# Two-layer hybrid decoder step on one core: experts get 96 slots and share tiles, three tiles for four experts

## The chip, the cores and the metric

The kernel runs on one core of one Trainium2 chip. Its time is the device time of one execution in microseconds (us). Before the change the median of three runs is 2099.64 us (2099.26 to 2105.79).

## The reference

The program is one inference step of a two-layer decoder for 512 prompt tokens and 32 sample tokens, 544 rows of 1024 float32 numbers in all. Each layer normalises its rows, projects them, runs a gated linear recurrence and a differential attention (the sample tokens also over a paged cache), projects back, and then runs a mixture of 16 experts. The change touches the experts alone:

```python
grp = jnp.argmax(lg1, axis=-1)                       # one group of 4
top_v, top_i = lax.top_k(lg2g, TOP_K_IN_GROUP)       # 2 of the 4 experts in it
w2 = jax.nn.softmax(top_v, axis=-1)
...
for e in range(N_EXPERTS):
    h = jax.nn.silu(xt @ w_gate[e]) * (xt @ w_up[e])
    y = y + (h * gates[:, e:e + 1]) @ w_down[e]
```

`w_gate` and `w_up` of an expert are 1024 x 512, `w_down` is 512 x 1024: three arrays of 2048 KB. Every token goes to two experts, so a layer has 1088 pairs of token and expert. The reference's router, run on the reference's inputs, gives these counts for the 16 experts. Layer 0: 62 58 58 68 51 41 60 62 103 82 112 77 72 63 75 44. Layer 1: 64 66 57 65 76 71 53 58 61 53 46 28 132 103 64 91.

## The kernel before, in words

Each engine has one written-out program, and semaphores order them. A layer is: norms and projections (L552 to L621), attention of the prompt beside the last projections, the pages of the cache with the recurrence between them (L653 to L850), the output projection with the second norm and the router's logits (L852 to L877), and then the experts, one after the other.

For the experts, every expert owns 128 slots, which is one tile of 128 rows. DVE turns the router's choice into a slot number for each token and expert (`psel`), and for an expert builds 0/1 matrices that say which token sits in which slot (`sel_build`, L1630, 128 x 640). TensorE multiplies them with a pair (token number, gate), `slot_ids` (L886). POOL gathers the tokens' rows from DRAM by those numbers (L1890). Then per expert TensorE runs, in this order of its loop: `gate_up` of this expert (L910, 2 x 8 products of a 128 x 128 block of tokens with 128 x 512 of the weights), `x_turn` of the next expert (L897, eight transposes), `down` of the previous expert (L931, 2 x 4 products), `slot_ids` of the expert after the next, and `h_turn` (L919, four transposes). A float32 product is two TensorE instructions in the profile, so L910 shows 32 for an expert and L931 16. ACT takes silu and copies results out, DVE multiplies silu, gate and up (L1753), and POOL stores the 128 rows of the result to `y_scratch` (L1835). At the end of a layer POOL gathers for each token its two result rows (L1912), and DVE adds them to the residual (L1799).

An expert with more than 128 tokens gets extra tiles. DVE plans them from the counts (`extra_plan`, L1582 to L1599). After the sixteen experts a loop on all engines runs once for each extra tile, with nothing beside it: ids, gather, transposes, products, store (L1033 to L1055 on TensorE). It waits for each step before the next.

SP loads the weights in the order of a plan into six slots of 4096 columns (2048 KB each), each load waiting until the last use of what its slot held:

```python
for e in range(NE):
    for k in range(3):
        plan.append((("gate", "up", "down")[k], l, e, (2, 3, 4, 5, 0, 1)[(3 * e + k) % 6]))
```

TensorE can also be given a stationary block of only 32 or 64 columns, whose result goes to 32 or 64 partitions of PSUM. The kernel does so for the sample tokens: `sample_chunks` (L582) puts four products of 32 columns into the four groups of 32 partitions. `quad_scores` (L673) and `quad_values` (L712) do the same over the cache, `level` (L819, L822, L825) uses 32 and, for one level, 64 columns.

Of the kernel before, what the change touches and what calls it, by code (L numbers as in the profile page):

```python
# [38 lines left out]
YROWS = NE * P  # L39
# [3 lines left out]
MAXX = 2 * TOK // P  # L43
AT0 = 8

XV = {"sel": 7, "ids": 10, "x": 12, "all": 13}
# [21 lines left out]
def constants():  # L68
# [3 lines left out]
    for i in range(PT):  # L72
# [20 lines left out]
        "ebase": np.broadcast_to(P * np.arange(NE)[None, :], (P, NE)),  # L93
# [27 lines left out]

def weight_plan():
    plan = []
    for l in range(L):
        plan += [("in", l, j, (2, 3, 0, 1)[j % 4]) for j in range(7)]
        plan += [("out", l, n, 1 - n) for n in range(2)]
        for e in range(NE):
            for k in range(3):
                plan.append((("gate", "up", "down")[k], l, e, (2, 3, 4, 5, 0, 1)[(3 * e + k) % 6]))
    where, count = {}, [0] * 6  # L130
# [9 lines left out]
def build(nc, t_in, t_out):  # L140
# [4 lines left out]
    with ctx:  # L145
# [28 lines left out]
        def wslot(s):  # L174
            return w_a[:, 4096 * s:4096 * (s + 1)] if s < 4 else h_a[:, 4096 * (s - 4):4096 * (s - 3)]
# [70 lines left out]
        smalls = sb("smalls", 2148)  # L246
# [61 lines left out]
        tg = small("id_and_gate", (NT, NE, 2))  # L308
        rk = small("y_rows_f", (2, NT))
        rki = small("y_rows", (2, NT), U32)  # L310
        idx = small("slot_tokens", (NE,), U32)
        gate = small("slot_gates", (NE,))

        rx = m_a[:, 5144:5160]
        cntx = shaped(m_a[:, 5096:5144], (3, NE))
        ohx = small("extra_expert", (MAXX, NE))
        ohx2 = shaped(m_a[:, 4968:5096], (MAXX, NE))
# [5 lines left out]
        tgx = small("extra_id_and_gate", (NT, 2))  # L323
        xid = small("extra_tokens", (1,), U32)
        xidf = small("extra_tokens_f", (1,))
        xgt = small("extra_gates", (1,))
# [3 lines left out]
        y_d = nc.dram_tensor("y_scratch", [YROWS + MAXX * P, D], F32, kind="Internal").ap()  # L330
# [4 lines left out]
        wl = [sem(f"w_loaded{i}") for i in range(6)]  # L335
        kl = [sem(f"x_tile_then_k_page_loaded{i}") for i in range(NK)]
        vl = [sem(f"v_quad_loaded{i}") for i in range(NV)]
        prep_a, prep_v = sem("lb_exps"), sem("prep_steps")
# [65 lines left out]
        def last_use(key):  # L404

            what, l, j = key
            if what == "in":
                return (tp_ps, 12 * l + PT * (j + 1)) if j < 3 else (fp_ps, 32 * l + 8 * (j - 2))
            if what == "out":
                return wo_ps, 10 * l + 2 * (PT - 1) + j + 1  # L410
            if what == "down":
                return y_ps, 2 * (NE * l + j) + 2
            return gu_ps, 2 * (NE * l + j) + (1 if what == "gate" else 2)
# [6 lines left out]
        def extra_tiles(eng, ready, body):  # L420

            eng.wait_ge(rk_ok, ready)
            n = eng.value_load(nxi[0:1, 0:1], min_val=0, max_val=MAXX)
            with eng.If(0 < n):
                with eng.Fori(0, MAXX) as t:
                    with eng.If(t < n):
                        body(t)

                        eng.sem_inc(passed, 1)

# [8 lines left out]
        def _(sp):  # L439
            with nc.allow_non_contiguous_dma(reason="small parameter columns"):  # L440
# [10 lines left out]
                def load_w(n):  # L451
# [32 lines left out]
                for l in range(L):  # L484
# [36 lines left out]
                    for q in range(3 * NE):  # L521
# [6 lines left out]
                    def extra(t):  # L528
                        e = sp.value_load(exi[0:1, bass.ds(t, 1)], min_val=0, max_val=NE - 1)
# [5 lines left out]
                    sp.wait_ge(*last_use(("down", l, NE - 2)))  # L535
# [6 lines left out]
        def _(pe):  # L542
# [336 lines left out]
            def slot_ids(l, e):  # L879

                E_ = l * NE + e
                pe.wait_ge(sel_ok, E_ + 1)
                if e >= 1:
                    pe.wait_ge(id_ok, E_)
                for i in range(NT):
                    x = mm(bank[7][:, 0:2], sels[e % 2][:, i, :], tg[:, i, e, :], start=(i == 0), stop=(i == NT - 1))  # L886
                x.then_inc(id_ps, 1)

            def x_turn(l, e):
                E_ = l * NE + e  # L890
                pe.wait_ge(xe_in[e % 2], 16 * (l * (NE // 2) + e // 2 + 1))
                if E_ >= 1:
                    pe.wait_ge(xe_ok, 2 * E_)
                for j in range(2):
                    for c in range(4):
                        k = 4 * j + c
                        x = tr(bank[j][:, c * P:(c + 1) * P], xe[e % 2][:, k * P:(k + 1) * P], ident)  # L897
                    x.then_inc(xe_ps, 1)

            def gate_up(l, e):  # L900

                E_ = l * NE + e
                pe.wait_ge(xe_ok, 2 * E_ + 2)
                if E_ >= 1:
                    pe.wait_ge(hg_ok, E_)
# [7 lines left out]
            def h_turn(l, e):  # L913
                E_ = l * NE + e
                pe.wait_ge(hg_ok, E_ + 1)
                if E_ >= 1:
                    pe.wait_ge(ht_ok, E_)
# [4 lines left out]
            def down(l, e):  # L922
                E_ = l * NE + e
                pe.wait_ge(ht_ok, E_ + 1)
                wwait(pe, ("down", l, e))
                w = weights(("down", l, e), 4)
                for n in range(2):
                    if E_ >= 1:
                        pe.wait_ge(y_ok, 2 * E_ - 1 + n)
                    for c in range(4):  # L930
                        x = mm(bank[5 + n][:, :], hT[e % 2][:, c, :], w[:, c, n * WB:(n + 1) * WB], start=(c == 0), stop=(c == 3))  # L931
# [3 lines left out]
            for l in range(L):  # L935
                if l:
                    pe.wait_ge(y_ok, 2 * NE * l)
# [80 lines left out]
                for e in range(NE):  # L1018
                    gate_up(l, e)
                    if e + 1 < NE:  # L1020
                        x_turn(l, e + 1)
                    if e >= 1:
                        down(l, e - 1)
                    if e + 2 < NE:
                        slot_ids(l, e + 2)
                    h_turn(l, e)
                down(l, NE - 1)

                def extra(t):
                    V_, A_ = t * XV["all"], t * XA["y"]  # L1030
                    pe.wait_ge(xv[l], V_ + XV["sel"])
                    for i in range(NT):
                        x = mm(bank[7][:, 0:2], sel[:, i, :], tgx[:, i, :], start=(i == 0), stop=(i == NT - 1))  # L1033
# [26 lines left out]
                pe.wait_ge(y_ok, 2 * NE * (l + 1))  # L1060
# [4 lines left out]
        def _(act):  # L1065
# [70 lines left out]
            for l in range(L):  # L1136
                norm_roots(2 * l)
                if l == 0:

                    act.wait_ge(prep_v, 1)  # L1140
                    A(lbe[:, :, :], lbe[:, :, :], ACT.Exp).then_inc(prep_a, 1)
                    A(dls[:, :, :], dls[:, :, :], ACT.Exp).then_inc(prep_a, 1)
# [28 lines left out]
                if l == 0:  # L1171

                    act.wait_ge(zero_st, 16 * MAXX)
# [70 lines left out]
                for e in range(NE + 1):  # L1244
                    if e < NE:
                        E_ = l * NE + e
                        act.wait_ge(gu_ps, 2 * E_ + 1)
                        if E_ >= 2:
                            act.wait_ge(hg_ok, E_ - 1)
                        A(silu[e % 2], bank[2][:, :], ACT.Silu).then_inc(si_ok, 1)  # L1250
                    if e >= 1:
                        E_ = l * NE + e - 1
                        act.wait_ge(y_ps, 2 * E_ + 1)
                        if E_ >= 2:
                            act.wait_ge(y_st[(e - 1) % 2], 16 * (E_ // 2))
                        A(yt[(e - 1) % 2][:, 0:WB], bank[5][:, :], ACT.Copy).then_inc(y_ok, 1)  # L1256
                        act.wait_ge(y_ps, 2 * E_ + 2)
                        A(yt[(e - 1) % 2][:, WB:D], bank[6][:, :], ACT.Copy).then_inc(y_ok, 1)
                    if e < NE:
                        E_ = l * NE + e  # L1260
                        act.wait_ge(ht_ps, E_ + 1)
                        A(hT[e % 2].rearrange("p c n -> p (c n)"), bank[4][:, :], ACT.Copy).then_inc(ht_ok, 1)  # L1262
# [10 lines left out]
                for b in range(2):  # L1273
                    act.wait_ge(y_st[b], 16 * (NE // 2) * (l + 1))
# [5 lines left out]
        def _(dve):  # L1280
# [53 lines left out]
            dve.wait_ge(prep_a, 2)  # L1334
# [204 lines left out]
            def route(l):  # L1539
# [21 lines left out]
                dve.wait_ge(rexp, 2 * l + 2)  # L1561
# [5 lines left out]
                b16 = lambda a: a.unsqueeze(2).to_broadcast([P, NT, NE])  # L1567
                t16 = r16.rearrange("p i g j -> p i (g j)")
                link(V.tensor_tensor(t16, f1, b16(r1[:, 6]), ALU.mult))
                link(V.tensor_tensor(psel[:, :, :], f2, b16(r1[:, 7]), ALU.mult))  # L1570
                V.tensor_copy(tg[:, :, :, 0], b16(con("tokid")))
                link(V.tensor_tensor(tg[:, :, :, 1], t16, psel[:, :, :], ALU.add))
# [6 lines left out]
            def extra_plan(l):  # L1579

                cnt = bank[6][:, NT * NE:(NT + 1) * NE]
                link(V.tensor_scalar(cntx[:, 0], cnt, float(P), None, ALU.is_gt))  # L1582
                for k in range(2, NT):
                    link(V.scalar_tensor_tensor(cntx[:, 0], cnt, float(P * k), cntx[:, 0], ALU.is_gt, ALU.add))
# [10 lines left out]
                link(V.tensor_scalar(kx[:, :], kx[:, :], 1.0, float(P), ALU.add, ALU.mult))  # L1595
# [3 lines left out]
                link(V.tensor_copy(nxi[:, :], cntx[:, 1, NE - 1:NE]))  # L1599
# [355 lines left out]
```

## Time and profile before

| | |
|---|---|
| median of 3 runs | 2099.64 us |
| time of the profiled execution | 2101.31 us |
| its span, first to last instruction | 2099.6 us |
| TensorE busy | 1868.8 us, 89% of the span |
| DVE, ACT, POOL busy | 595.4, 505.8, 183.3 us |
| mean granted TensorE clock | 0.94 |
| read from and written to DRAM | 413.89 and 37.36 MB |

An engine's busy time is the sum over its instructions. A row of the chain of waits is a piece of the chain of work that ended last: its start in us from the start of the span, its length, and what it was. The profiled execution took 1.7 us more than the span and the median.

### The profile page before, as it was taken

The page shows a single profiled execution, that of the slowest core. Times are in us where ns is not written, and L with a number is a line of the kernel's source. Part 1 is how long each engine was busy: PE and PEld are TensorE (multiplying, and loading weights), DVE is VectorE, ACT ScalarE, POOL GpSimd, SP SyncE. Part 2 cuts the span into 40 slices and gives each one's busy share as a digit, 9 for nine tenths or more (in the row PEclk, how much of TensorE's full clock was granted, in tenths as well). Part 3 has the DMA queues.
Part 4 walks back from the last instruction along what each step waited for, and adds up shares of the span by engine and source line. Part 5 has one row for each costly group of instructions (what it writes and reads, how often), then busy time and mean ns, then how long its engine had stood idle before and what let it go on. Part 6 is the DMA issues. An engine that isn't in the chain of part 4 may idle for free. (4 is left out here: it accounts for less than half of the span.)

```text
span 2099.6 us, 30189 instructions
## 1 busy us (share of the span) xinstructions
PE 1868.8 (89%) x11372; PEld 1095.0 (52%) x11372; DVE 595.4 (28%) x1635; ACT 505.8 (24%) x1072; POOL 183.3 (9%) x236
## 2 busy tenths in 40 slices
PE   7999978887979999999499998888898899999970
PEld 3467755664454454444245776566444444554430
DVE  3205445332242111110420453534313311111103
ACT  2123245644010011111111233565411011111001
POOL 1000012101000001000200000210100010010002
PEclk9999989998979999999799999999998899999985
DMA  8311068986534988986612103988862389988744
GB/s 287 124 68 50 1 205 300 320 294 236 221 123 155 329 307 317 332 327 216 244 56 107 41 21 117 329 295 300 299 234 103 110 317 330 329 299 327 269 150 147
DMA packets 209281, 453.23 MB, mean 216 GB/s; under 512 B 23217, under 2 KB 23218, under 8 KB 209138
## 3 DMA queue, kind: packets, MB, share of 16 engines
q1 hardware_dynamic: 189986, 383.52, 52.4%
q0 software_dynamic: 19152, 67.77, 8.4%
q8 instruction: 93, 1.52, 0.3%
q14 instruction: 50, 0.41, 0.1%
HBM read 413.89 MB, written 37.36 MB: 215 GB/s over the span
## 5 line engine op out<-in xcount | busy, mean ns | idle before, releaser
L910 PE MATMUL bank<-wslots,heads 128*128 128x512 f32 x768 | 339.0, 598 | 2.8 <-DVE heads L1623 2.8
L621 PE MATMUL bank<-xT,wslots 128*128 128x272 f32 x1024 | 241.8, 393 | 1.5 <-ACT heads L1170 0.8
L910 PEld LDWEIGHTS bank<-wslots,heads 128*128 128x128 f32 x768 | 146.3, 192 | 182.0 <-issue 178.4
L621 PEld LDWEIGHTS bank<-xT,wslots 128*128 128x128 f32 x1024 | 191.8, 190 | 40.5 <-issue 3.2
L662 PE MATMUL bank<-cst,wslots 128*128 128x128 f32 x1024 | 164.6, 289 | 17.7 <-ACT wslots L1220 7.2
L575 PE MATMUL bank<-wslots,xT 128*128 128x512 f32 x384 | 172.2, 604 | 0.0
L1753 DVE SCALAR_TENSOR_TENSOR temps<-temps,smalls,bank 128x512 f32<-128x512 f32 x32 | 23.9, 747 | 432.7 <-PE bank L910 432.7
L662 PEld LDWEIGHTS bank<-cst,wslots 128*128 128x128 f32 x1024 | 116.0, 145 | 47.1 <-issue 37.3
L575 PEld LDWEIGHTS bank<-wslots,xT 128*128 128x128 f32 x384 | 72.5, 193 | 89.3 <-issue 89.1
L862 PE MATMUL bank<-wslots,xT 128*128 128x512 f32 x256 | 115.1, 610 | 3.8 <-DVE xT L1522 3.8
L931 PE MATMUL bank<-wslots,temps 128*128 128x512 f32 x256 | 112.7, 593 | 1.5 <-ACT temps L1262 1.5
L910 PE MATMUL bank<-hgrn,heads 128*128 128x512 f32 x256 | 112.7, 593 | 0.1
L931 PE MATMUL bank<-hgrn,temps 128*128 128x512 f32 x256 | 112.5, 592 | 0.0
L1220 ACT ACTIVATE wslots<-bank 128x512 f32<-128x512 f32 x128 | 75.7, 593 | 101.0 <-PE bank L662 92.6
L1220 ACT ACTIVATE heads<-bank 128x512 f32<-128x512 f32 x128 | 74.5, 594 | 96.8 <-PE bank L662 96.4
L1256 ACT ACTIVATE heads<-bank 128x512 f32<-128x512 f32 x32 | 19.1, 597 | 323.2 <-PE bank L931 323.2
L862 PEld LDWEIGHTS bank<-wslots,xT 128*128 128x128 f32 x256 | 49.7, 196 | 66.5 <-issue 62.3
L1470 DVE TENSOR_SCALAR_CACHE_REDUCE heads<-bank 128x512 f32<-128x512 f32 x64 | 44.3, 692 | 121.0 <-PE bank L673 108.3
L712 PE MATMUL bank<-wslots,heads 128*32 128x128 f32 x2048 | 75.2, 291 | 3.8 <-ACT heads L1235 3.8
L712 PEld LDWEIGHTS bank<-wslots,heads 128*32 128x32 f32 x2048 | 59.7, 117 | 32.5 <-ACT heads L1235 18.4
L1250 ACT ACTIVATE temps<-bank 128x512 f32<-128x512 f32 x32 | 19.1, 597 | 238.3 <-PE bank L910 238.3
L931 PEld LDWEIGHTS bank<-wslots,temps 128*128 128x128 f32 x256 | 47.4, 190 | 55.5 <-issue 53.5
(332 smaller groups left out, 2077.9 us busy)
## 6 DMA issues: line engine op xcount, KB each, us to landing
wslots<-in_w_up SPq DMA_DIRECT2D x33, 2048.0 KB, 21.2
wslots<-in_cache_k SPq DMA_DIRECT2D x256, 256.0 KB, 4.5
wslots<-in_cache_v SPq DMA_DIRECT2D x256, 256.0 KB, 4.6
wslots<-in_w_gate SPq DMA_DIRECT2D x17, 2048.0 KB, 16.3
hgrn<-in_w_down SPq DMA_DIRECT2D x17, 2048.0 KB, 10.6
hgrn<-in_w_gate SPq DMA_DIRECT2D x16, 2048.0 KB, 16.5
wslots<-in_w_down SPq DMA_DIRECT2D x16, 2048.0 KB, 10.6
wslots<-in_w_in SPq DMA_DIRECT2D x14, 2048.0 KB, 10.0
```

Source lines behind the costliest of these rows:

```text
L575: x = mm(bank[2 + m % 2][:, :], xT[:, c, tok(i)], w[:, c, :], start=(c == 0), stop=(c == DC - 1))
L621: x = mm(bank[6 + g % 2][:, 0:HALF], w[:, c, h * P:(h + 1) * P], xT[:, c, half * HALF:(half + 1) * HALF], start=(c == 0), stop=(c == DC - 1))
L662: x = tr(bank[s % 2][:, h * P:(h + 1) * P], kpage[s % NK][:, h, :], ident)
L712: x = mm(bank[5][32 * h:32 * h + 32, 0:HD], ptq[par][:, j, 32 * h:32 * h + 32], vquad[v % NV][:, j, h, :], start=(q == 0 and j == 0), stop ...
L862: x = mm(bank[2 + s][:, :], oT[:, c, tok(i)], w[:, c, :], start=(c == 0), stop=(c == DC - 1))
L910: x = mm(bank[2 + k][:, :], xeT[e % 2][:, c, :], w[:, c, :], start=(c == 0), stop=(c == DC - 1))
L931: x = mm(bank[5 + n][:, :], hT[e % 2][:, c, :], w[:, c, n * WB:(n + 1) * WB], start=(c == 0), stop=(c == 3))
L1220: A(ktb[s // 4 % 2][:, s % 4].rearrange("p h n -> p (h n)"), bank[s % 2][:, :], ACT.Copy).then_inc(kt_ok, 1)
L1250: A(silu[e % 2], bank[2][:, :], ACT.Silu).then_inc(si_ok, 1)
L1256: A(yt[(e - 1) % 2][:, 0:WB], bank[5][:, :], ACT.Copy).then_inc(y_ok, 1)
L1470: tell(V.tensor_scalar(scr[G_ % 6], bank[2][:, :], 1.0, None, ALU.mult, ALU.max, accum_out=mx5[:, g % 4:g % 4 + 1]), sq_ok)
L1753: link(V.scalar_tensor_tensor(hgt, silu[e % 2], gate[:, e:e + 1], bank[3][:, :], ALU.mult, ALU.mult), hg_ok)
```

## The change

An expert now has 96 slots, so four experts fill three tiles of 128, and twelve tiles hold sixteen experts. A thirteenth tile holds the first two overflow units, of 64 slots each, whichever experts they belong to. Further units would go through the old loop; from the counts above, both layers have exactly two units (layer 0: 103 and 112 tokens, layer 1: 132 and 103). A tile holds slots of two experts (the thirteenth of up to two), so each product is split along the tile's slots into parts (`tile_parts`): a part is a range of slots of one expert, and each has its own product with its own weights and its own group of partitions. The parts are, from the function:

```
tile 0, 3, 6, 9:   0-32, 32-64, 64-96 of one expert, 96-128 of the next
tile 1, 4, 7, 10:  0-32, 32-64 of one expert, 64-128 of the next
tile 2, 5, 8, 11:  0-32 of one expert, 32-64, 64-96, 96-128 of the next
tile 12:           0-64 and 64-128, the two overflow units
```

The order of TensorE's loop is as before, over tiles. The gate is no longer multiplied in on DVE within the tile; it is multiplied in when the result rows are added at the layer's end. The ids product has one column instead of two. The weights have a seventh slot (over `xT`, free once the logits are done), and their plan goes by first and last use. The weights of the thirteenth tile are loaded by an expert number read from memory. The extra plan has room for 15 units (8 before).

```diff
-YROWS = NE * P
+CAP, XCAP = 96, 64
+TILES = NE * CAP // P + 1
+YROWS = NE * CAP
-MAXX = 2 * TOK // P
+MAXX = 15
+ZT = 8
...
+def tile_parts(t):
+
+    if t == TILES - 1:
+        return [(NE, 0, XCAP), (NE + 1, XCAP, P)]
+    parts = []
+    for e in range(NE):
+        lo, hi = max(CAP * e - P * t, 0), min(CAP * (e + 1) - P * t, P)
+        while lo < hi:
+            z = min(hi, lo + (32 if (CAP * e - P * t) % 64 or t % 3 != 1 else 64))
+            parts.append((e, lo, z))
+            lo = z
+    return parts
+
+def tiles_of(e):
+    return [t for t in range(TILES) if any(e == x for x, _, _ in tile_parts(t))]
+
 def weight_plan():
+    need = []
+    for e in range(NE + 2):
+        t = tiles_of(e)
+        need += [(3 * t[0], e, "gate", 3 * t[-1]), (3 * t[0] + 1, e, "up", 3 * t[-1] + 1), (3 * t[0] + 5, e, "down", 3 * t[-1] + 5)]
+    need.sort(key=lambda x: x[:2])
...
-        for e in range(NE):
-            for k in range(3):
-                plan.append((("gate", "up", "down")[k], l, e, (2, 3, 4, 5, 0, 1)[(3 * e + k) % 6]))
+        free = {s: k - 7 for k, s in enumerate((2, 3, 4, 5, 0, 1, 6))}
+        for _, e, what, last in need:
+            slot = min(free, key=lambda s: free[s])
+            free[slot] = last
+            plan.append((what, l, e, slot))
...
+                    elif j >= NE:
+                        sp.wait_ge(rk_ok, l + 1)
+                        e = sp.value_load(exi[0:1, j - NE:j - NE + 1], min_val=0, max_val=NE - 1)
+                        src = t_in["w_" + what][l, bass.ds(e, 1)].rearrange("o k n -> (o k) n")
...
-                    for q in range(3 * NE):
+                    for q in range(3 * (NE + 2)):
+                        if q == 6:
+                            sp.wait_ge(lg_ps, NT * (l + 1))
...
-            def gate_up(l, e):
+            def gate_up(l, t):
+                parts = tile_parts(t)
                 for k, what in enumerate(("gate", "up")):
-                    wwait(pe, (what, l, e))
-                    w = weights((what, l, e), DC)
+                    for e, _, _ in parts:
+                        wwait(pe, (what, l, e))
                     for c in range(DC):
-                        x = mm(bank[2 + k][:, :], xeT[e % 2][:, c, :], w[:, c, :], start=(c == 0), stop=(c == DC - 1))
+                        for e, a, z in parts:
+                            x = mm(bank[2 + k][a:z, :], xeT[T_ % 2][:, c, a:z], weights((what, l, e), DC)[:, c, :], start=(c == 0), stop=(c == DC - 1))
                     x.then_inc(gu_ps, 1)
...
-            def down(l, e):
+            def down(l, t):
                     for c in range(4):
-                        x = mm(bank[5 + n][:, :], hT[e % 2][:, c, :], w[:, c, n * WB:(n + 1) * WB], start=(c == 0), stop=(c == 3))
+                        for e, a, z in parts:
+                            x = mm(bank[5 + n][a:z, :], hT[T_ % 2][:, c, a:z], weights(("down", l, e), 4)[:, c, n * WB:(n + 1) * WB],
+                                   start=(c == 0), stop=(c == 3))
...
             def extra_plan(l):
-                link(V.tensor_scalar(cntx[:, 0], cnt, float(P), None, ALU.is_gt))
-                for k in range(2, NT):
-                    link(V.scalar_tensor_tensor(cntx[:, 0], cnt, float(P * k), cntx[:, 0], ALU.is_gt, ALU.add))
+                link(V.tensor_scalar(cntx[:, 0], cnt, float(CAP), None, ALU.is_gt))
+                for k in range(1, -(-(TOK - CAP) // XCAP)):
+                    link(V.scalar_tensor_tensor(cntx[:, 0], cnt, float(CAP + XCAP * k), cntx[:, 0], ALU.is_gt, ALU.add))
...
             def sel_build(l, t):
+                for e in range(NE):
+                    base = CAP * e - P * t
+                    lo, hi = max(base, 0), min(base + CAP, P)
+                    if lo < hi:
+                        x = V.scalar_tensor_tensor(dst[:, :, lo:hi], iota[:, lo:hi].unsqueeze(1).to_broadcast([P, NT, hi - lo]), float(-base),
+                                                   psel[:, :, e].unsqueeze(2).to_broadcast([P, NT, hi - lo]), ALU.add, ALU.is_equal)
...
-                    link(V.scalar_tensor_tensor(hgt, silu[e % 2], gate[:, e:e + 1], bank[3][:, :], ALU.mult, ALU.mult), hg_ok)
+                    link(V.tensor_tensor(hgt, silu[T_ % 2], bank[3][:, :], ALU.mult), hg_ok)
...
-                        link(V.tensor_tensor(hid[0:r, i, :], hid[0:r, i, :], yg[2 * i + k][0:r, :], ALU.add), moe_add)
+                        link(V.scalar_tensor_tensor(hid[0:r, i, :], yg[2 * i + k][0:r, :], r1[0:r, 6 + k, i:i + 1], hid[0:r, i, :], ALU.mult, ALU.add), moe_add)
```

## Rows read from the trace of the kernel before

**Rows 1.** The page's busy line.
```profile
PE 1868.8 (89%) x11372; PEld 1095.0 (52%) x11372; DVE 595.4 (28%) x1635; ACT 505.8 (24%) x1072; POOL 183.3 (9%) x236
```

**Rows 2.** Chain of waits, one expert of layer 1: start us, us, what.
```profile
1680.34 13.73 PE bank L910 x32
1694.07 0.87 PE bank L897 x8
1694.94 6.87 PE bank L931 x16
1701.81 1.01 PE bank L886 x10
1702.82 0.49 PE bank L919 x4
```

**Rows 3.** PE's waits over the experts of layer 1: total us, times, longest.
```profile
PE bank L910 <- DVE heads L1623: 1.4, 1, 1.4
```

**Rows 4.** Busy by window (us; engines; clock, DMA share, GB/s), then GB/s, 1704 to 1930.
```profile
1544.00:1564.00 20.00, 20.00 (x47) 8.77 (x47) 2.98 (x5) 1.44 (x3) 0.55 (x1) 1.00 0.98 371
640.00:1000.00 360.00, 358.75 (x1077) 177.16 (x1075) 46.55 (x87) 37.85 (x64) 25.64 (x29) 1.00 0.81 292
...
GB/s 346 410 386 152 323 413 386 170 297 410 391 195 279 410 389 222 263 406 394 241 244 399 392 264 218 397 394 293 194 397 394 314 185 381 394 341 154 377 398 364
```

**Rows 5.** Timeline of PE, sample rows of layer 1: start us, us, engine, line, operation, shapes.
```profile
1583.42 3.64 PE L582 MATMUL bank<-wslots,xT 128*32 128x512 f32 x32
```

**Rows 6.** Timeline of PE where 32-column products end and 128-column ones begin.
```profile
1586.46 0.60 PE L582 MATMUL bank<-wslots,xT 128*32 128x512 f32 x2
1586.99 1.13 PE L862 MATMUL bank<-wslots,xT 128*128 128x512 f32 x2
```

**Rows 7.** Timeline of PE, from 32 stationary columns to 64.
```profile
373.43 0.27 PE L712 MATMUL bank<-wslots,heads 128*32 128x128 f32 x1
373.63 0.27 PE L825 MATMUL bank<-hgrn 128*64 128x64 f32 x1
```

**Rows 8.** Timeline of PE, from 32 stationary columns to 32 on another line.
```profile
320.15 0.29 PE L712 MATMUL bank<-wslots,heads 128*32 128x128 f32 x4
320.26 0.36 PE L819 MATMUL bank<-hgrn 128*32 128x32 f32 x22
```

**Rows 9.** Chain of waits before layer 1's experts: DVE's extra plan.
```profile
1633.04 0.18 DVE temps L1582
...
1633.25 0.18 DVE temps L1584
...
1634.31 0.30 DVE smalls L1589
...
1637.39 0.70 DVE heads L1623
```

**Rows 10.** Chain of waits at the end of layer 1: the extra tile.
```profile
2006.99 0.60 ACT heads L1258
...
2011.55 7.64 DMA heads<-xn_scratch,smalls
...
2022.79 16.65 PE bank L1044 x32
...
2042.24 7.15 PE bank L1055 x16
...
2058.55 0.98 POOL hgrn L1912
```

**Rows 11.** Timelines of ACT and of POOL at the end of layer 0.
```profile
999.54 0.60 ACT L1258 ACTIVATE heads<-bank 128x512 f32<-128x512 f32 x1 [2.84 <-PE bank L931]
...
1004.16 0.98 POOL L1912 DMA_INDIRECT hgrn<-y_scratch,smalls  x1 [3.19 <-DMA y_scratch<-heads]
```

More of the change, by code:

```diff
@@ L42 @@
 HALF = TOK // 2
-MAXX = 2 * TOK // P
+MAXX = 15
+ZT = 8
 AT0 = 8
-XV = {"sel": 7, "ids": 10, "x": 12, "all": 13}
+XV = {"sel": 4, "ids": 5, "x": 7, "all": 8}
 XP = {"ids": 1, "x": 2, "gate_up": 3, "h": 4, "all": 5}
@@ L410, in last_use @@
                 return wo_ps, 10 * l + 2 * (PT - 1) + j + 1
+            t = TILES * l + tiles_of(j)[-1]
             if what == "down":
-                return y_ps, 2 * (NE * l + j) + 2
-            return gu_ps, 2 * (NE * l + j) + (1 if what == "gate" else 2)
+                return y_ps, 2 * t + 2
+            return gu_ps, 2 * t + (1 if what == "gate" else 2)
         def projected(l, n):
@@ L877, in logits, with slot_ids, x_turn @@
                 x.then_inc(lg_ps, 1)
[L879 to L884, printed above, removed]
+            def slot_ids(l, t):
+                T_ = l * TILES + t
+                pe.wait_ge(sel_ok, T_ + 1)
+                if T_ >= 1:
+                    pe.wait_ge(id_ok, T_)
                 for i in range(NT):
-                    x = mm(bank[7][:, 0:2], sels[e % 2][:, i, :], tg[:, i, e, :], start=(i == 0), stop=(i == NT - 1))
+                    x = mm(bank[7][:, 0:1], sels[T_ % 2][:, i, :], tokid[:, i:i + 1], start=(i == 0), stop=(i == NT - 1))
                 x.then_inc(id_ps, 1)
[L889 to L893, printed above, removed]
+            def x_turn(l, t):
+                T_ = l * TILES + t
+                pe.wait_ge(xe_in[T_ % 2], 16 * (T_ // 2 + 1))
+                if T_ >= 1:
+                    pe.wait_ge(xe_ok, 2 * T_)
                 for j in range(2):
@@ L920, in h_turn @@
                 x.then_inc(ht_ps, 1)
-            def down(l, e):
[L923 to L926, printed above, removed]
+            def down(l, t):
+                T_ = l * TILES + t
+                pe.wait_ge(ht_ok, T_ + 1)
+                parts = tile_parts(t)
+                for e, _, _ in parts:
+                    wwait(pe, ("down", l, e))
                 for n in range(2):
-                    if E_ >= 1:
-                        pe.wait_ge(y_ok, 2 * E_ - 1 + n)
+                    if T_ >= 1:
+                        pe.wait_ge(y_ok, 2 * T_ - 1 + n)
                     for c in range(4):
-                        x = mm(bank[5 + n][:, :], hT[e % 2][:, c, :], w[:, c, n * WB:(n + 1) * WB], start=(c == 0), stop=(c == 3))
+                        for e, a, z in parts:
+                            x = mm(bank[5 + n][a:z, :], hT[T_ % 2][:, c, a:z], weights(("down", l, e), 4)[:, c, n * WB:(n + 1) * WB],
+                                   start=(c == 0), stop=(c == 3))
                     x.then_inc(y_ps, 1)
@@ L1017, in _ @@
                 x_turn(l, 0)
[L1018 to L1027, printed above, removed]
+                for t in range(TILES):
+                    gate_up(l, t)
+                    if t + 1 < TILES:
+                        x_turn(l, t + 1)
+                    if t >= 1:
+                        down(l, t - 1)
+                    if t + 2 < TILES:
+                        slot_ids(l, t + 2)
+                    h_turn(l, t)
+                down(l, TILES - 1)
                 def extra(t):
@@ L1243, in _ @@
                 A(r1[:, 2], r1[:, 2], ACT.Exp).then_inc(rexp, 1)
[L1244 to L1262, printed above, removed]
+                for t in range(TILES + 1):
+                    T_ = l * TILES + t
+                    if t < TILES:
+                        act.wait_ge(gu_ps, 2 * T_ + 1)
+                        if T_ >= 2:
+                            act.wait_ge(hg_ok, T_ - 1)
+                        A(silu[T_ % 2], bank[2][:, :], ACT.Silu).then_inc(si_ok, 1)
+                    if t >= 1:
+                        b = (T_ - 1) % 2
+                        act.wait_ge(y_ps, 2 * T_ - 1)
+                        if T_ >= 3:
+                            act.wait_ge(y_st[b], 16 * ((T_ - 1) // 2))
+                        A(yt[b][:, 0:WB], bank[5][:, :], ACT.Copy).then_inc(y_ok, 1)
+                        act.wait_ge(y_ps, 2 * T_)
+                        A(yt[b][:, WB:D], bank[6][:, :], ACT.Copy).then_inc(y_ok, 1)
+                    if t < TILES:
+                        act.wait_ge(ht_ps, T_ + 1)
+                        A(hT[T_ % 2].rearrange("p c n -> p (c n)"), bank[4][:, :], ACT.Copy).then_inc(ht_ok, 1)
                 def extra(t):
@@ L1633, in ids_out, with extra_slots @@
-            def ids_out(l, e):
-                E_ = l * NE + e
-                dve.wait_ge(id_ps, E_ + 1)
-                V.tensor_copy(idx[:, e:e + 1], bank[7][:, 0:1])
-                link(V.tensor_copy(gate[:, e:e + 1], bank[7][:, 1:2]), id_ok)
+            def extra_slots(oh, first):
+                t16 = r16.rearrange("p i g j -> p i (g j)")
+                link(V.tensor_tensor(t16, psel[:, :, :], oh, ALU.mult))
+                link(V.tensor_reduce(psx[:, :], t16, AX, ALU.add))
+                link(V.tensor_tensor(psx[:, :], psx[:, :], first, ALU.subtract))
@@ new lines, in sel_build @@
+            def sel_build(l, t):
+                T_ = l * TILES + t
+                if T_ >= 2:
+                    dve.wait_ge(id_ps, T_ - 1)
+                dst = sels[T_ % 2]
+                if t == TILES - 1:
+                    for u in range(2):
+                        extra_slots(ohx[:, u:u + 1, :].to_broadcast([P, NT, NE]), kx[:, u:u + 1].to_broadcast([P, NT]))
+                        x = V.tensor_tensor(dst[:, :, XCAP * u:XCAP * (u + 1)], iota[:, 0:XCAP].unsqueeze(1).to_broadcast([P, NT, XCAP]),
+                                            psx[:, :].unsqueeze(2).to_broadcast([P, NT, XCAP]), ALU.is_equal)
+                        if u == 0:
+                            link(x)
+                    link(x, sel_ok)
+                    return
+                for e in range(NE):
[4 more added lines that the diff above has]
+                                                   psel[:, :, e].unsqueeze(2).to_broadcast([P, NT, hi - lo]), ALU.add, ALU.is_equal)
+                link(x, sel_ok)
@@ L1639, in _, with ids_out @@
+            def ids_out(l, t):
+                T_ = l * TILES + t
+                dve.wait_ge(id_ps, T_ + 1)
+                link(V.tensor_copy(idx[:, t:t + 1], bank[7][:, 0:1]), id_ok)
             for l in range(L):
```

179 lines of the change are left out of this document (81 added, 98 removed).

## The prediction

> **What bounds the kernel now.** I read the page's busy line first: TensorE is busy for 89% of the span, the next engine for 28% [rows 1]. Then the chain of waits through the experts, where the change is made. One expert is five pieces of TensorE on end, 13.73 + 0.87 + 6.87 + 1.01 + 0.49 = 22.97 us, and nothing stands between them [rows 2]. PE's waits over all sixteen experts of layer 1 name one of any weight, 1.4 us ahead of the first product [rows 3]. So the phase is TensorE's own time, at full clock (1.00, that is 2.4 GHz, in the window over layer 0's experts [rows 4]). One product of 128 columns by 512 takes 2 x 13.73 / 32 = 0.858 us, each of its two instructions 0.429. The DMA comes next: an expert moves three loads of 2.097 MB, a gather and a store of 0.524 MB each, 7.34 MB in 22.97 us, 320 GB/s; the windows show 371 GB/s over 20 us and peaks near 400 [rows 4]. That is cover, but not much. Behind the experts of layer 1 stands the one extra tile, in which the chain goes through gather, products and store one by one [rows 10].
>
> **The extra tile.** Layer 1 has an expert with 132 tokens. With 96 slots and two units in the thirteenth tile no unit is left for the loop in either layer. In layer 1 the last result copy starts at 2006.99 and the first gather of results at 2058.55, 51.6 us later [rows 10]. Layer 0 has no extra tile, and there the same two are 999.54 and 1004.16, 4.6 us apart [rows 11]. I take off 51.6 - 4.6 = 46.9 us (unrounded rows), once.
>
> **Fewer tiles.** Thirteen for sixteen: 3 x 22.97 = 68.9 us less in a layer, if a tile cost what an expert costs.
>
> **Narrow products, one width.** A tile of four 32-column parts has 4 products for each one of before. Sixteen such products of 512 in four groups of partitions are the 32 instructions of L582, 3.64 us from the first start to the last end, and the tail of the last is 0.17 past its streaming: about 3.5 for four rounds of four, 0.87 for a round against 0.858 for one full product [rows 5]. So the four groups run side by side, and tiles 0, 2, 3, 5, 6, 8, 9, 11 cost in their products what an expert costs; tile 12 with two groups of 64 likewise. The Trainium skill (TensorE: Matmul & The Clock Gate, "Part 3: Packing small matmuls") says a weight load overlaps running matmuls only where the row group differs; column parts share all rows, so by that every load would stand in the open. The row says no; the price by the rule is among the rivals.
>
> **Change of width.** Between L582 (32 columns) and L862 (128) the last narrow instruction starts at 1586.47 and the next at 1586.99, 0.52 where streaming takes 0.43; and the second of the new ones starts 0.53 behind the first, since its predecessor's weights had to be loaded in the open, 0.10 for 128 columns [rows 6]. So a change to 128 costs 0.20, and by column count a change to 64 costs 0.09 + 0.05, to 32 0.09 + 0.03. A tile now goes narrow, 128 (`x_turn`), narrow (`down`), 128 (ids and `h_turn`), narrow: 2 x 0.20 + 2 x 0.12 = 0.64 us, 8.3 in a layer of thirteen.
>
> **Mixed tiles.** Here I chose against the change's description. `tile_parts` tests (96e - 128t) % 64. In tile 1 expert 1 starts at -32, which leaves 32, so its 64 slots are cut 32 and 32, while expert 2 starts at 64 and gets one part of 64. Tiles 1, 4, 7 and 10 therefore alternate 32, 32, 64 within every chunk. What does the width cost when the groups are free? On partitions that do not collide, one trace row decides: L712 (32 columns, last product on partitions 96 to 127) is followed by L825 (64 columns, partitions 0 to 63), and L825 starts 0.20 after the last of L712 [rows 7]. Where 32 follows 32, L819 starts 0.11 after L712's first, just when its own group has streamed 128 columns [rows 8]. So 64 behind 32 waits until everything has streamed, and 0.09 more. The Trainium skill (TensorEngine Tiling, "Key Properties") states this as a drain whenever the tiling mode changes; the rows agree, and they give the price.
> A chunk is then: the two 32s side by side, 0.858; change, 0.14; the 64 alone, 0.858; change, 0.12: 1.98 us instead of 0.858. A tile has 8 + 8 + 8 chunks: 24 x 1.12 = 27.0 us more, four such tiles 108 us in a layer. Bounds: nothing, if the widths run together after all; and 24 x (2.57 + 0.26 - 0.858) = 47.5 a tile, 190 a layer, if all three run in a row. I take 27.0: rows 5 show that equal widths overlap, rows 7 that unequal ones don't.
>
> **DMA.** 18 sets of weights instead of 16. Three tiles of a cycle need four sets, 25.2 MB, and three gathers and stores, 3.1 MB: 28.3 MB. With a mixed tile the cycle lasts 3 x 23.6 + 27.0 = 97.8 us, 290 GB/s, below today's 320. The seven slots are filled before the first tile. Nothing is late, I take 0.
>
> **DVE and ACT.** Before the first product stands the extra plan, 1633.04 to 1637.39, and `x_out` waits behind it on DVE [rows 9]. Four more steps of 16 elements at 0.21 are 0.8. Seven steps grow from 128 to 240 elements: 0.30 against 0.18 for 16 [rows 9] is 0.001 an element, 0.12 each, 0.8. The first slot matrices come from two instructions each instead of one, 0.2 to 0.4. Together 1.9 us a layer. The four removed gate steps lay before the wait for the slot counts and give nothing. Inside the experts' window DVE is busy for 13% and ACT for 11% [rows 4]; that work stays hidden by its products. At the end the ten residual steps take a multiply more: 0.5 us in all.
>
> **Sum.** A layer: -68.9 + 8.3 + 108.0 + 1.9 = +49.3. Twice that, 98.6, less 46.9, plus 0.5: +52 us. The profiled execution's 2101.3 becomes 2153.5; it lies 1.7 above the median, so I forecast 2152.
>
> **The rivals.**
> Widths overlap (the change does what its title says, in effect). Against it: rows 7. For it: only four such places in the trace, and with a product of 128 columns, never 512. Then a cycle of three tiles takes 3 x 23.6 = 70.8 us on TensorE, and its 28.3 MB at 371 GB/s take 76.3, so the DMA becomes the bound: 5.5 late in each of three cycles (the first has seven loads ahead), 16.5 a layer; 0 at 400 GB/s, 53 at today's 320. A layer: -68.9 + 8.3 + 1.9 + 16.5 = -42.2. In all -84.4 - 46.9 + 0.5 = -131: 1969, from 1936 to 2042. This is the side of faster. It decides from the point where a mixed chunk costs under 1.44 us: then 96 chunks x (1.44 - 0.858) = 56 a layer and the total stands at zero.
> The 32s of a mixed chunk don't overlap fully. A 32's second instruction may hold up the next 32's first: 3 x 0.429 + 0.858 + 0.26 = 2.41 a chunk, 24 x 4 x 0.43 = 41 more a layer, 2234. All in a row: 2316. L582's rounds speak against both.
> Weight loads in the open. With narrow parts that share rows, four loads of 0.026 (a quarter of 0.10, [rows 6]) ahead of each of 48 instruction rounds in a tile: 5.0 us, 130 over 26 tiles: 2282. This is the outcome of the skill's rule above. L582's 32 loads show none of it.
>
> **How the numbers follow.** Mixed tiles drain as priced: 0.74, its own range 2115 to 2190 (a change of width 0.2 dearer or cheaper in each of 2 x 96 x 2 places is 77 us, half of that is the range). Widths overlap: 0.16. Partial or no overlap of the 32s: 0.06. Loads open: 0.02. Something between the first two: 0.02. The range runs from 2095 to 2235: it holds all of the first case but its tails, and the staggered one. Within 0.3% (6.3 us, what a measurement can tell here) would need a chunk of 1.41 to 1.47 us: 0.02. Faster: 0.17. Slower: 0.81.
>
> **What the profile after must show.** (1) No instruction of the extra loop, and about 4.6 us from last copy to first gather in both layers. (2) Tiles 0 and 2 with 13.7 us for `gate_up`, 6.9 for `down`. (3) Tile 1 with about 31.7 and 15.9; if it shows 13.7 too, the widths overlap and the forecast is wrong by 216 us less the DMA's stalls. (4) PE waits on weight DMAs near zero; if waits on wslots or xT loads of over 10 us a cycle stand before L-lines of `gate_up`, the DMA is the bound. (5) First product 2 us later behind the router than before. The forecast is wrong if (3) fails, or if tile 12, of one width, costs more than 24 us.

## The result, and the profile after

The changed kernel takes 2147.44 us (median of 4, 2145.67 to 2149.4) beside 2100.83 of the kernel before: 1.0226 of it, 95% interval 1.0207 to 1.0244. The forecast was 2152, range 2095 to 2235. Its profiled execution has a span of 2145.6 us, 46.0 more than before. The page's busy line, which answers to [rows 1], shows more TensorE time, not less:

```profile
PE 1930.6 (90%) x14050; PEld 950.5 (44%) x14050; DVE 575.4 (27%) x1596; ACT 489.5 (23%) x1044; POOL 170.2 (8%) x222
```

The chain of waits over a tile of one width (tile 3) and the mixed tile behind it (tile 4) of layer 1 answers to [rows 2]. L950 is `gate_up`, L935 `x_turn`, L974 `down` of the tile before, L924 the ids, L959 `h_turn`:

```profile
1777.51 13.87 PE bank L950 x128
1791.38 1.02 PE bank L935 x8
1792.41 7.00 PE bank L974 x64
1799.41 1.21 PE bank L924 x10
1800.62 0.49 PE bank L959 x4
1801.11 31.76 PE bank L950 x96
1832.87 1.02 PE bank L935 x8
...
1857.49 15.88 PE bank L974 x48
```

Four times as many products as an expert had take 13.87 us instead of 13.73 [rows 2]; three quarters of that number, of two widths, take 31.76. The `down` of a mixed tile takes 15.88 where the others take 7.00. The timeline of PE resolves the mixed tile into its chunks:

```profile
1801.04 1.05 PE L950 MATMUL bank<-hgrn,heads 128*32 128x512 f32 x4
1802.03 1.07 PE L950 MATMUL bank<-wslots,heads 128*64 128x512 f32 x2
1803.03 1.05 PE L950 MATMUL bank<-hgrn,heads 128*32 128x512 f32 x4
1804.01 1.07 PE L950 MATMUL bank<-wslots,heads 128*64 128x512 f32 x2
```

A chunk (one block of 128 of the sum, for all three parts) is 1.99 us: four instructions of 32 columns in 0.99, that is two rounds of two side by side, then two of 64 columns in 0.99, then again. The one wait of PE from 1700 us to the last tile of layer 1, and the window over layer 0's tiles, say that nothing else is in the way: no weight load is waited for, the clock is 1.00 and the DMA moves 282 GB/s.

```profile
PE bank L974 <- ACT temps L1305: 0.7, 1, 0.7
```
```profile
640.00:1020.00 380.00, 380.00 (x2231) 105.78 (x2231) 36.80 (x73) 27.46 (x46) 19.02 (x22) 1.00 0.78 282
```

At the end of layer 1 the timeline of ACT has the last copy and the chain the first gather, 5.2 us apart, with no extra loop between (51.6 in [rows 10]):

```profile
2098.37 0.60 ACT L1302 ACTIVATE heads<-bank 128x512 f32<-128x512 f32 x1 [2.84 <-PE bank L974]
```
```profile
2099.26 3.52 DMA y_scratch<-heads
...
2103.56 0.98 POOL hgrn L1966
```

Where the 46.0 us of span are, from the two traces: from the first product of the tiles to the last copy, layer 0 +44.3 and layer 1 +44.9; last copy to first gather, -0.6 and -46.4; ids to first product, +1.3 in each layer; the end behind the last gathers, +1.0. The stretches that the change does not touch differ by -8.1 us ahead of layer 0's ids and +8.2 between layer 0's gathers and layer 1's ids; they cancel.

### The profile page after: what moved, and what is told of

The parts are those of the page before. It is cut to its first block and busy times, and to the rows that moved or that the text cites. A ratio compares the mean times of both kernels' runs of the same rounds, so it can differ in the third digit from the quotient of the medians.

```text
span 2145.6 us, 35371 instructions
## 1 busy us (share of the span) xinstructions
PE 1930.6 (90%) x14050; PEld 950.5 (44%) x14050; DVE 575.4 (27%) x1596; ACT 489.5 (23%) x1044; POOL 170.2 (8%) x222
## 5 line engine op out<-in xcount | busy, mean ns | idle before, releaser
L950 PE MATMUL bank<-wslots,heads 128*32 128x512 f32 (+1 forms) x1696 | 364.8, 606 | 5.4 <-DVE heads L1660 5.4
L950 PE MATMUL bank<-hgrn,heads 128*32 128x512 f32 (+1 forms) x864 | 211.2, 597 | 0.0
L950 PEld LDWEIGHTS bank<-wslots,heads 128*32 128x32 f32 (+1 forms) x1696 | 82.8, 115 | 247.9 <-issue 241.4
L974 PE MATMUL bank<-wslots,temps 128*32 128x512 f32 (+1 forms) x832 | 181.0, 597 | 0.0
L1812 DVE TENSOR_TENSOR temps<-temps,bank 128x512 f32<-128x512 f32 x26 | 17.9, 689 | 514.2 <-PE bank L950 514.2
L974 PE MATMUL bank<-hgrn,temps 128*32 128x512 f32 (+1 forms) x352 | 138.6, 602 | 1.4 <-ACT temps L1305 1.4
L950 PE MATMUL bank<-xT,heads 128*32 128x512 f32 (+1 forms) x384 | 87.7, 595 | 0.0
L950 PEld LDWEIGHTS bank<-hgrn,heads 128*32 128x32 f32 (+1 forms) x864 | 45.7, 111 | 81.4 <-issue 81.4
L974 PEld LDWEIGHTS bank<-wslots,temps 128*32 128x32 f32 (+1 forms) x832 | 40.8, 112 | 86.4 <-issue 86.4
```

What stands on the lines that cost most here:

```text
L950: x = mm(bank[2 + k][a:z, :], xeT[T_ % 2][:, c, a:z], weights((what, l, e), DC)[:, c, :], start=(c == 0), stop=(c == DC - 1))
L974: x = mm(bank[5 + n][a:z, :], hT[T_ % 2][:, c, a:z], weights(("down", l, e), 4)[:, c, n * WB:(n + 1) * WB], start=(c == 0), stop=(c == 3))
```

## The experiments

Each ran beside the kernel before on the same chip. Times are medians; the ratio is to the kernel before.

**One width in every tile.**
```diff
-            z = min(hi, lo + (32 if (CAP * e - P * t) % 64 or t % 3 != 1 else 64))
+            z = min(hi, lo + (64 if t % 3 == 1 else 32))
```


> The changed kernel with tiles 1, 4, 7 and 10 cut in two parts of 64 columns each, so that no tile mixes widths. Theory (a change of width makes the next product wait until everything has streamed): gate_up of tile 1 falls from 31.76 to 13.9 us, down from 15.88 to 7.0, which takes 107 us off a layer, 214 in all: 1933 us if the weights keep up. They need 28.3 MB in a cycle of three tiles of 70.8 us, 400 GB/s, so I expect waits on weight loads, 5 to 15 us a cycle, and 1950 to 2000 us in all, most likely 1966. Rival one (the price of tile 1 is that three parts with two experts' weights compete, not the width): tile 1 stays above 25 us and the time stays above 2100. Rival two (the DMA can't exceed the 320 GB/s of the kernel before on average): 2040.

Measured: 1944.2 us, 0.9238 (0.9200 to 0.9275). The chain over tiles 3 and 4 of layer 1:

```profile
1643.39 18.53 DMA wslots<-in_w_up
...
1662.05 8.77 PE bank L950 x64
1670.82 1.03 PE bank L935 x8
1671.85 7.00 PE bank L974 x64
...
1680.55 13.88 PE bank L950 x64
```

The mixed tile's 31.76 us became 13.88: the price was the mixture, and the streams of two experts in one tile cost nothing. The one condition is worth 203 us. And the bound has moved: the chain now runs through a load of w_up. The window over the tiles of layer 0 shows the DMA engines full:

```profile
680.00:900.00 220.00, 216.60 (x1677) 79.83 (x1673) 28.59 (x58) 22.09 (x37) 15.61 (x18) 1.00 1.03 391
```

The waits on weights are short, though: `gate_up` of every third tile takes 14 to 18 us instead of 13.87, about 1.3 us over at the median. Part of that is not the wait itself: behind the one in the chain above TensorE's granted clock was 0.81 from 1662 to 1671 us (1.00 in the 9 us before), and the second half of that `gate_up` took 8.77 us, where half of 13.87 is 6.9. I had reckoned with 371 GB/s and 5.5 us a cycle; at 391 the cycle's 28.3 MB take 72.4 us against 70.8 of TensorE, 1.6 us.

**All parts 32 columns wide.**
```diff
-            z = min(hi, lo + (32 if (CAP * e - P * t) % 64 or t % 3 != 1 else 64))
+            z = min(hi, lo + 32)
```
(and four 32s in the thirteenth tile)

> The changed kernel with all parts 32 columns wide, four to each tile, the thirteenth too. Theory: the same as with one width per tile, within 3 us of that kernel, since only the change of width costs and not the width; tile 1 takes 13.9 and 7.0. Rival (fewer, wider parts are cheaper by themselves, since fewer weight loads stand in the open): slower than two parts of 64 by 0.1 us a chunk, 20 us in all.

Measured: 1946.0 us, 0.9257 (0.9229 to 0.9285). Tile 1 takes 13.87 and 7.00. The width itself costs nothing, nor does the number of parts; what costs is two widths in one tile.

**Mixed, but ordered by width.**
```diff
+                    for width in sorted({z - a for _, a, z in parts}):
                         for c in range(DC):
                             for e, a, z in parts:
+                                if z - a == width:
```
(in `down` likewise)

> The changed kernel with its mixed parts 32, 32, 64, but in tiles 1, 4, 7 and 10 all chunks of the 32s come first and then all chunks of the 64: two changes of width in a bank instead of sixteen (eight in down). Theory: what is serial stays serial, 2 x 0.858 us a chunk, and only the changes go. gate_up of tile 1: 16 x 1.716 + 4 x 0.13 = 28.0 us instead of 31.76; down 8 x 1.716 + 4 x 0.13 = 14.2 instead of 15.88. That is 5.4 us a tile, 43 in all: 2104. Rival (the cost lies in the changes alone, and once a width's products stand in a row the 64 starts beside the last of the 32s or the groups overlap): gate_up near 14 to 16 us and the time below 2000.

Measured: 2103.4 us, 1.0007 (0.9987 to 1.0028). The chain, a mixed tile's `down` beside the next tile, and then a mixed `gate_up` (L952 and L978 here):

```profile
1734.98 14.27 PE bank L978 x48
...
1750.95 13.87 PE bank L952 x128
...
1774.55 28.00 PE bank L952 x96
```

And the timeline of PE in that `gate_up`, where the last pair of 32s ends and the 64s begin:

```profile
1780.94 0.60 PE L952 MATMUL bank<-hgrn,heads 128*32 128x512 f32 x2
1781.47 0.64 PE L952 MATMUL bank<-wslots,heads 128*64 128x512 f32 x1
```

This splits the price. The mixed order has 31 changes of width inside a `gate_up`, this one three; the 28 are worth 31.76 - 28.00 = 3.76 us, 0.134 each. The rest, 28.00 - 13.87 = 14.1 us, is 13.7 of streaming that no longer overlaps, and the three changes left. The first 64 starts 0.53 us after the last 32s, where streaming takes 0.43, although its partitions had been idle since the bank began: 64 columns and 32 columns never stream together. The time, 2103.4 beside 2099.2 us of the kernel before, is also close to where the change as a whole pays nothing (see below).

**No extra tile in the kernel before.**
```diff
-                link(V.tensor_copy(nxi[:, :], cntx[:, 1, NE - 1:NE]))
+                link(V.tensor_scalar(nxi[:, :], cntx[:, 1, NE - 1:NE], 0.0, None, ALU.mult))
```


> The kernel before with the number of extra tiles set to zero: the tokens of the one expert with 132 beyond its 128 slots are left out. It prices the extra tile. Theory: last result copy to first gather in layer 1 falls from 51.6 to 4.6 us, and the time from 2101 to 2054. Rival (the gathers and the last norm start earlier into other traffic and give part back): 2060 to 2070.

Measured: 2052.0 us, 0.9772 (0.9737 to 0.9806): 47 us less than the 2099.2 beside it, as priced. The chain from the last copy on:

```profile
2003.54 0.60 ACT L1258 ACTIVATE heads<-bank 128x512 f32<-128x512 f32 x1 [2.84 <-PE bank L931]
```
```profile
2004.58 4.84 DMA y_scratch<-heads
...
2010.21 0.98 POOL hgrn L1912
```

The first line is from ACT's timeline. It is 6.7 us now, not 4.6: the last store landed in 4.84 us. So 51.6 - 6.7 = 44.9 us of the 47 stand in this stretch; the rest is within what the kernel before varies by. Against this kernel the changed one is 95 us slower (2147.4 and 2052.0): 89 of that are its tiles (44.3 and 44.9 in the traces) and 2.6 the longer plan; what is left is not assigned.

**The order of the two inner loops** (in the one-width kernel).
```diff
-                    for c in range(DC):
-                        for e, a, z in parts:
+                    for e, a, z in parts:
+                        for c in range(DC):
```
(in `down` likewise)

> The one-width kernel with the two inner loops swapped: all 8 (in down 4) chunks of one part, then those of the next part. Theory (a product waits only for its own group of partitions, and later ones can pass it, as L819 started before the last of L712 in the kernel before): the groups still overlap in part, but a run of 16 instructions on one group must fit the engine's lookahead. If it does, gate_up stays at 13.9 us and the time at 1944. Rival (products start in program order, so a group's run holds up the next group): four parts in a row take 4 x 6.87 = 27.5 us for each of gate and up, a four-part tile's gate_up 55 instead of 13.9, down 28 instead of 7, a two-part tile twice its own; 8 x 62 + 5 x 21 = 600 us a layer more, 3100 us in all. I hold the first for likelier where the run is 8 instructions (down), and leave gate_up open.

Measured: 2649.4 us, 1.2609 (1.2584 to 1.2634). Neither expectation: the groups overlap, but little. The chain:

```profile
2007.77 15.78 PE bank L974 x64
...
2025.25 43.24 PE bank L950 x128
```

`gate_up` has eight runs of 16 instructions, 54.9 us in a row, and takes 43.24; `down` has eight runs of 8, 27.5 in a row, and takes 15.78. Both are 11.7 us short, over seven changes of part (three in each bank and one from bank to bank). The timeline of PE shows one of the changes:

```profile
2029.50 1.45 PE L950 MATMUL bank<-wslots,heads 128*32 128x512 f32 x3
2030.36 0.62 PE L950 MATMUL bank<-hgrn,heads 128*32 128x512 f32 x1
2030.78 0.59 PE L950 MATMUL bank<-wslots,heads 128*32 128x512 f32 x1
2030.81 0.59 PE L950 MATMUL bank<-hgrn,heads 128*32 128x512 f32 x1
...
2031.64 0.59 PE L950 MATMUL bank<-wslots,heads 128*32 128x512 f32 x1
2031.67 1.88 PE L950 MATMUL bank<-hgrn,heads 128*32 128x512 f32 x4
```

The last four instructions of a part (weights in `wslots`) run beside the first four of the next (`hgrn`), and no more. At all seven changes it is four, in `down` too, so the length of the run plays no part: 7 x 4 x 0.429 = 12.0 us, less 0.3 for starts that come 0.03 late. So the order in the changed kernel, all parts within a chunk, is what makes the packing work at all; it is worth 708 us here (2649.4 and 1941.7).

**One width from tile to tile** (all-32 kernel, transposes and ids in four 32-column products too).
```diff
-                        x = tr(bank[j][:, c * P:(c + 1) * P], xe[T_ % 2][:, k * P:(k + 1) * P], ident)
+                        for a in range(0, P, 32):
+                            x = mm(bank[j][a:a + 32, c * P:(c + 1) * P], xe[T_ % 2][:, k * P + a:k * P + a + 32], ident, start=True, stop=True)
```
(`h_turn` and the ids likewise)

> The all-32 kernel with the transposes and the ids products of the tiles cut in four 32-column products each too, so that TensorE changes width nowhere between tiles. Theory: 0.6 us a tile goes, x_turn from 1.02 to 0.87, ids from 1.14 to 1.0 or less, h_turn from 0.56 to 0.45, and the cycle of three tiles falls from 70.8 to 69 us on TensorE. But the weights need 28.3 MB at the 391 GB/s that the windows of the one-width kernel show, 72.4 us, so the waits on loads grow by what the products give and the time stays within 4 us of 1946. Rival (the loads are late only by their order and slots, not by rate): 16 us faster, 1930.

Measured: 1945.8 us, 0.9262 (0.9246 to 0.9277). The time is as expected, for another reason. The chain of layer 1:

```profile
1650.05 13.73 PE bank L952 x128
1663.78 1.75 PE bank L937 x64
1665.53 6.82 PE bank L977 x62
1672.35 0.40 PE bank L925 x35
1672.74 0.96 PE bank L962 x32
```

`x_turn` rose from 1.02 to 1.75 and `h_turn` from 0.56 to 0.87 (from its first start to that of the next line): a transpose is one instruction in the trace (8 for 8), a product is two (64 for 32), so their streaming doubled. That ate the changes of width saved (13.87 to 13.73, 7.00 to 6.87) and the cheaper ids. TensorE's sum for a tile is 23.6 us in both, so this run does not tell rate from order.

**Six weight slots.**
```diff
-        free = {s: k - 7 for k, s in enumerate((2, 3, 4, 5, 0, 1, 6))}
+        free = {s: k - 6 for k, s in enumerate((2, 3, 4, 5, 0, 1))}
```


> The one-width kernel with six weight slots instead of seven (the one over xT is not used). Theory: the seventh slot is what keeps the DMA engines at 391 GB/s; with six the loads start later and the DMA stands idle at times, and each cycle waits 3 to 8 us more, 8 cycles: 25 to 60 us slower, 1970 to 2005. Rival (the rate alone decides, the slots don't matter): 1944, within 4.

Measured: 2002.5 us, 0.9532 (0.9516 to 0.9548), 61 us slower than the one-width kernel beside it (1941.7), at the upper end of what the theory gave. PE's waits over layer 0's tiles, and the window:

```profile
PE bank L950 <- DMA wslots<-in_w_up: 22.2, 4, 6.2
```
```profile
700.00:900.00 200.00, 183.90 (x1366) 68.00 (x1370) 25.31 (x51) 17.33 (x29) 12.12 (x14) 0.96 0.97 357
```

One slot less and the loads start later: 357 GB/s instead of 391, and TensorE idle for 16 of 200 us. The idle costs twice: in the window from 690 to 712 us, about the first such wait, the granted clock was 0.84, and `gate_up` of every third tile takes 21 to 22 us instead of the 14 to 16 with seven slots. In the changed kernel, whose mixed tiles leave the DMA at 282 GB/s, the seventh slot should have nothing to do; that was not tried.

**Rate or order: narrow ids, and half of w_up left out.** Three variants of the all-32 kernel, with that kernel beside them (1943.1 us, 0.9259, 0.9238 to 0.9280).
```diff
-                    x = mm(bank[7][:, 0:1], sels[T_ % 2][:, i, :], tokid[:, i:i + 1], start=(i == 0), stop=(i == NT - 1))
+                    for a in range(0, P, 32):
+                        x = mm(bank[7][a:a + 32, 0:1], sels[T_ % 2][:, i, a:a + 32], tokid[:, i:i + 1], start=(i == 0), stop=(i == NT - 1))
...
+                    part = ch // 2 if what == "up" else ch
```


> The all-32 kernel with the ids products alone cut in four 32-column products (they stand behind the narrow down products, so no change of width is added). The kernel with all turns narrow showed 0.44 us for them instead of 1.14, so a tile costs TensorE 0.7 less, 15 us over 22 tiles. Theory (the weights come at the DMA's full rate and bound the cycle): the waits on loads grow by nearly as much, and the time falls by 0 to 5 us. Rival (the waits on loads are a matter of order): 15 us faster, 1930.

> The all-32 kernel with only the first four of the eight chunks of each w_up loaded (the rest of the slot keeps what it held, so this part of the computation is left out): 56.6 of 345 MB less in both layers' expert phases, a quarter of what the load of up moves in bytes per set being 1.05 of 6.29 MB. Theory: all waits on weights vanish, gate_up is 13.87 us in every tile but the first, and the time falls by the 13 us that the all-32 kernel's gate_up takes over that: 1932. Rival (waits come from the slots' order): waits stay, 1945.

> Both: narrow ids products and half of each w_up left out. Theory: with the DMA out of the way the 15 us of the narrow ids products are worth 15 us: 1917. Against the kernel with half w_up alone this prices the edit without the DMA, against the kernel with narrow ids alone it prices the DMA.

(The byte count in the second expectation is wrong: it is 1.05 MB in each of 36 sets, 37.7 MB in all.)

| | all bytes | half of w_up |
|---|---|---|
| ids in 128 columns | 1943.1 | 1929.3 (0.9188, 0.9168 to 0.9209) |
| ids in 32 columns | 1937.6 (0.9241, 0.9221 to 0.9261) | 1910.1 (0.9102, 0.9083 to 0.9121) |

The same edit of TensorE's work is worth 19.2 us with the DMA relieved and 5.5 us without, and the latter two intervals overlap. The traces say it more sharply: from the first `gate_up` of a layer to the last, the narrow ids save 7.7 and 6.5 us in the two layers with half of w_up left out, and 0.9 and 0.5 with all bytes. The windows over layer 0, narrow ids first and half of w_up second:

```profile
700.00:900.00 200.00, 194.67 (x2047) 67.31 (x2040) 27.56 (x55) 19.70 (x33) 12.27 (x16) 0.99 1.03 390
```
```profile
700.00:900.00 200.00, 200.00 (x1820) 71.26 (x1816) 27.57 (x55) 19.55 (x33) 13.59 (x16) 1.00 0.92 337
```

With fewer bytes TensorE is busy for all 200 us. So the one-width kernels stand at the DMA's rate. I had priced the ids at 15 us, all at full clock; the first two of a layer run at the lower one (1.2 GHz, a granted clock of 0.50), and from them to the first `gate_up` it is 9.5 us instead of 12.5 in both layers, with all bytes too.

The kernel with all parts 32 columns and narrow ids has the lowest median of those that leave nothing out, 1937.6 us, 0.902 of the changed one; its interval overlaps those of the other one-width kernels with seven slots.

## Why the prediction was right, point by point

- **Mixed tiles**, the step that set the sign: forecast 31.7 and 15.9 us for `gate_up` and `down`, measured 31.76 and 15.88; 107.1 us a layer against 108. Two things made it: running `tile_parts` by hand instead of taking the title's word, and one pair of rows [rows 7, 8] that shows what a change of width does between free groups. The one-width kernel shows that it was the mixture of widths; the kernel ordered by width splits it into streaming alone (13.7 us of a `gate_up`) and 31 changes (4.1), and puts a change at 0.134 us where I had 0.13.
- **Equal widths side by side**: forecast the price of a full product; 13.87 us for 128 instructions, 0.433 for a round of four. The Trainium skill (TensorE: Matmul & The Clock Gate, "Part 3: Packing small matmuls") says that a weight load overlaps running products only where the row group differs. The traces here don't agree for column parts, which share all rows. The 5.0 us a tile that were priced for loads in the open did not come; four narrow loads hide in each round.
- **Changes between tiles**: forecast 0.64 us a tile, measured 13.87 + 1.02 + 7.00 + 1.21 + 0.49 - 22.97 = 0.62.
- **Three tiles fewer**: 68.9 us a layer, as the tile's price shows. The phase as a whole came to +44.3 and +44.9 where the terms give 107.1 + 8.1 - 68.9 = 46.3. The difference is at the ends, where the first tile has no `down` beside it and the last two have no ids, and so fewer changes of width.
- **The extra tile**: forecast 46.9, measured 46.4 in the change and 47 alone (44.9 of it in the stretch that the forecast was read from).
- **DMA**: forecast nothing late in the changed kernel, and no load was waited for. In the rival the rate was mis-sized, 371 for 391 GB/s, so its 1969 was 25 us too high: the one-width kernel is at 1944.
- **Extra plan and slot matrices**: forecast 1.9 us a layer, measured 1.3; the residual steps take 1.30 us instead of 1.24, about as forecast.
- **Where the change would pay nothing**: a slip of the prediction that did not enter the forecast. It put the even point at 1.44 us for a mixed chunk, and 1.41 to 1.47 for within 0.3%. Its own terms give 2 x (96 x (1.44 - 0.858) - 68.9 + 8.3 + 1.9) - 46.9 + 0.5 = -52 us there, and zero at 1.71, 1.68 to 1.74 for within 0.3%. The kernel ordered by width bears this out. Its mixed chunks take (28.00 + 14.27) / 24 = 1.76 us, which makes +9 us by these terms; less the 6 us by which the sum is too high (below) that is +3, and it measured +4 (2103.4 and 2099.2).

The sum of the forecast was +52; the traces give +46. Of the 6 us, 5.6 are in the two phases (3.4 at their ends, 1.8 in the mixed tiles), 1.2 in the plan, the rest in the stretches at the layers' ends, by half a microsecond each.

What stays open: why the untouched stretches moved by 8 us in either layer, in opposite directions. They vary by such amounts between executions of like code: the first product of layer 0's tiles starts at 624.3 us in the changed kernel's trace and at 632.1 and 627.7 in the two of the one-width kernel, which do the same up to there. No run was made for it.

## What to carry to other kernels

Packing several narrow products into the array works only if neighbours in program order have the same width and different groups: check both by printing the cut of every tile, since one arithmetic slip in a rarely read condition cost more than the whole idea brings. When a change adds bytes while it takes products away, put both on one scale for a steady cycle (here 28.3 MB against 70.8 us); it tells where the next edit will stop paying. A serial tail that runs once can be worth as much as several per cent of the main phase, and its price stands in the chain, between the last thing that it waits for and the first that waits for it.

## What the runs showed of the hardware

- A change between 32 and 64 stationary columns cost 0.134 us (mean of 28) on top of full serialisation, also where the partitions do not meet: the two widths never streamed together.
- Of equal widths, exactly four instructions of the next group of partitions ran beside the last four of the group before, in runs of 8 and of 16: 43.2 us against 13.9 for the same products in another order.
- The DMA engines moved 391 GB/s over 220 us for one core with seven slots of 2048 KB, and 357 over 200 us with six.
- A wait of TensorE for a load cost more than its length: the granted clock was 0.81 in the 9 us behind one.
- A float32 transpose took one instruction where the same transposition as a product took two: 1.02 against 1.75 us for eight of 128 x 128.
